# Converting the w_in weights straight into the resident weight slots, and spreading the rest of the conversion over the first tile

## Chip, cores and metric

One Trainium2 chip, all 8 cores, each running the same program on its own share of the batch. The metric is the device time in microseconds of the slowest core for one execution. Lower is better.

## What is computed

A transformer layer on two inputs: per core one sequence of 4096 tokens (`xa`) and two of 2048 tokens (`xb`), each token 2048 wide. Cut to what matters:

```python
h = rms_norm(x, pre_g)
z = h @ w_in                                  # 2048 x 5632
q, k, v, g_attn, u, vg, g_gmlp = jnp.split(z, IN_SPLITS, axis=-1)
a = window_attention(rope(q), rope(k), v, sink) * silu(g_attn)
m = spatial_gating(gelu(u), gelu(vg), ln_g, ln_b, ws, bs) * silu(g_gmlp)
y = jnp.concatenate([a, m], axis=-1) @ w_out  # 2048 x 2048
x = x + rms_norm(y, post_g)
x = x + sigmoid(x @ w_pg) * (p @ w_pe)        # 2048 x 2048, 256 x 2048
```

All inputs are fp32. The matrix products run in bf16, so the weights have to be converted once per execution; `pre_g` is multiplied into the rows of `w_in` on the way.

## The kernel before

**Scheduling by hand.** `build` calls `S.add(engine, fn, reads, writes, dma_key)` in program order (`Sched`, L35). Each engine gets its own operations in exactly that order, with semaphore waits worked out from the read and write tokens. All DMAs are issued by SyncE (SP), so one wait in SP's list holds back every DMA that stands behind it, and likewise on ScalarE (ACT), VectorE (DVE), GpSimd (POOL) and TensorE (PE).

**Setup** (L268 to L315): small parameter loads, masks, the transposed spatial weights `wsT` and `Bias`.

**Phase 0, conversion** (L322 to L377): `conv_jobs` has 42 jobs. 22 are halves of the 11 column pieces of `w_in` (512 columns each), 16 are halves of the 4 pieces of `w_out` and of `w_pg`, 4 are the pieces of `w_pe`. A half is 2 MB of fp32 in (L343), 8 scalings by `gk` on DVE (L364) or ACT (L362), or one cast for the other weights (L354, L352), and 1 MB of bf16 out to a scratch tensor in HBM (L367: `win_s`, `wout_s`, `wpg_s`, `wpe_s`). There are three fp32 staging buffers and three bf16 ones, laid over `ys`, `XH`, `GU` and `NN`. The load of job j+2 is issued before the conversion of job j:

```python
for j in range(len(conv_jobs)):
    if j + 2 < len(conv_jobs):
        conv_in(j + 2)
    conv_do(j)
```

**Tiles.** There are 16 tiles of 4 blocks of 128 tokens (`NB`), plus a neighbour block on each side where the sequence goes on; tile 0 has 5 blocks. `stage0` (L396) loads x block by block into two buffers, computes the norm on ACT and DVE and transposes the result into `hT`. Tile 0's `stage0` stands behind phase 0; those of the later tiles are woven into `piece_pg` of the tile before.

**Plan.** Each tile is a list of pieces. The eleven `w_in` pieces come first, in the order 2 (`piece_kv`), 0 and 1 (`piece_q`), 7 and 8 (`piece_vg`), 3 and 4 (gate, `ga`), 5 and 6 (`u`), 9 and 10 (`gg`), then the spatial products (L683), four of `w_out`, the residual part, four of `w_pg`. A piece's weights are one 2 MB load from scratch into one of two resident slots `wr` (`load_piece`, L459). The loop at the end issues the load of the next piece before the piece itself:

```python
ensure_loaded(pi)
if pi in nxt_real:
    ensure_loaded(nxt_real[pi])
fn(loaded[pi])
```

**Evacuation.** A block of a piece is 16 matmuls into one of 8 PSUM banks taken in turn (`bank`). For q and k, `rope_evac` runs three DVE operations (L498 to L504) and two on POOL, and then PE transposes the result; that transpose is deferred until behind the matmuls of the next block (`run_deferred`), so it stands in PE's order. `piece_vg` evacuates on ACT (L570, L574), and after the second vg piece DVE normalises (L598). The gate pieces evacuate on ACT and carry the attention in hooks: `att_qk` (PE, exp on ACT, mask on POOL) and `att_pv` (PE, then on DVE L659, L663, L664, L667).

Of the kernel before, what the change touches and what calls it, by code (L numbers as in the profile page):

```python
# [9 lines left out]
BF16 = mybir.dt.bfloat16  # L10
AF = mybir.ActivationFunctionType
ALU = mybir.AluOpType
# [139 lines left out]
def build(seqs, rows_a, rows_b, max_ops=None, marks=None):  # L152
# [21 lines left out]
    win_s = nc.dram_tensor("win_s", [11, 128, 8192], BF16).ap()  # L174
    wout_s = nc.dram_tensor("wout_s", [4, 128, 8192], BF16).ap()
    wpg_s = nc.dram_tensor("wpg_s", [4, 128, 8192], BF16).ap()
    wpe_s = nc.dram_tensor("wpe_s", [4, 128, 1024], BF16).ap()

    S = Sched()
    S.group_keys.add("setup")  # L180
    with ExitStack() as st:
        st.enter_context(nc.allow_non_contiguous_dma(reason="tiny per-partition parameter loads"))

        def sb(name, shape, dt):
            return st.enter_context(nc.sbuf_tensor("sb_" + name, shape, dt))
# [8 lines left out]
        XHt = sb("XH", [128, 4096], F32)  # L194
# [3 lines left out]
        ys = sb("ys", [128, 4, 2048], F32)  # L198
# [7 lines left out]
        GUt = sb("GU", [128, 8192], BF16)  # L206
# [3 lines left out]
        NNt = sb("NN", [128, 4096], BF16)  # L210
# [23 lines left out]
        gk = sb("gk", [128, 16], F32)  # L234
        stt = sb("stt", [128, 64], F32)
        wr = sb("wr", [128, 2, 8192], BF16)
        wpe = sb("wpe", [128, 2, 1024], BF16)
        _sf = ys[:, :, :].rearrange("p (s a) c -> p s (a c)", s=2)
        _sb = GUt[:, :].rearrange("p (s c) -> p s c", s=2)
        stg_f = [_sf[:, 0, :], _sf[:, 1, :], XHt[:, :]]  # L240
        stg_b = [_sb[:, 0, :], _sb[:, 1, :], NNt[:, :]]

        psum = [st.enter_context(nc.psum_tensor("ps%d" % i, [128, 512], F32)) for i in range(8)]
        psb = [p[:, :].bitcast(BF16) for p in psum]
        bank_ctr = [0]
# [53 lines left out]
        def f_wsT(e):  # L299
            for h in range(8):  # L300
# [4 lines left out]
              reads=[("ps", k0)], writes=["wsT"])  # L305
        for half in range(2):
# [3 lines left out]
                reads=["ones", "wsT"], writes=[("ps", kk)])  # L310
            for h4 in range(4):
                h = 4 * half + h4
                S.add("dve", lambda e, kk=kk, h=h, h4=h4: e.scalar_tensor_tensor(
                    out=Bias[:, h, :], in0=psum[kk][:, h4 * 128:(h4 + 1) * 128], scalar=lnb[:, h:h + 1],
                    in1=bs_bc[:, h * 128:(h + 1) * 128], op0=ALU.mult, op1=ALU.add),  # L315
                    reads=[("ps", kk), "lnb", ("tmpA", 0)], writes=[("Bias", h)])

        def mark(nm):
            if marks is not None:
                marks.append((nm, len(S.ops)))  # L320
        mark("setup_done")
        conv_jobs = []  # L322
        w_in_v = w_in.rearrange("(kc p) n -> p kc n", p=128)
        w_out_v = w_out.rearrange("(kc p) n -> p kc n", p=128)
        w_pg_v = w_pg.rearrange("(kc p) n -> p kc n", p=128)
        w_pe_v = w_pe.rearrange("(kc p) n -> p kc n", p=128)
        for i in range(11):
            for half in range(2):
                conv_jobs.append((w_in_v[:, 8 * half:8 * half + 8, i * 512:(i + 1) * 512],
                                  win_s[i, :, half * 4096:(half + 1) * 4096], 8, 8 * half, ("win", i)))  # L330
        for (wv, ws_, nm) in ((w_out_v, wout_s, "wout"), (w_pg_v, wpg_s, "wpg")):
            for i in range(4):
                for half in range(2):
                    conv_jobs.append((wv[:, 8 * half:8 * half + 8, i * 512:(i + 1) * 512],
                                      ws_[i, :, half * 4096:(half + 1) * 4096], 8, None, (nm, i)))
        for i in range(4):
            conv_jobs.append((w_pe_v[:, :, i * 512:(i + 1) * 512], wpe_s[i, :, :], 2, None, ("wpe", i)))
        conv_eng = ["dve", "act"]

        def conv_in(j):  # L340
            src, dst, nk, gk0, tok = conv_jobs[j]
            s = j % 3
            S.add("sp", lambda e: e.dma_start(out=stg_f[s][:, 0:nk * 512].rearrange("p (k c) -> p k c", k=nk), in_=src),  # L343
                  writes=[("stgf", s)], dma_key=("cin", s))

        def conv_do(j):
            src, dst, nk, gk0, tok = conv_jobs[j]
            s = j % 3
            eng = conv_eng[j % 2]
            if gk0 is None:  # L350
                if eng == "act":
                    f = lambda e: e.copy(out=stg_b[s][:, 0:nk * 512], in_=stg_f[s][:, 0:nk * 512])  # L352
                else:
                    f = lambda e: e.tensor_copy(out=stg_b[s][:, 0:nk * 512], in_=stg_f[s][:, 0:nk * 512])  # L354
            else:
                def f(e):
                    for kc in range(nk):
                        o = stg_b[s][:, kc * 512:(kc + 1) * 512]
                        i_ = stg_f[s][:, kc * 512:(kc + 1) * 512]
                        sc = gk[:, gk0 + kc:gk0 + kc + 1]  # L360
                        if eng == "act":
                            ins = e.mul(out=o, in_=i_, mul=sc)  # L362
                        else:
                            ins = e.tensor_scalar(out=o, in0=i_, scalar1=sc, scalar2=None, op0=ALU.mult)  # L364
                    return ins
            S.add(eng, f, reads=[("stgf", s), "gk"], writes=[("stgb", s)])
            S.add("sp", lambda e: e.dma_start(out=dst, in_=stg_b[s][:, 0:nk * 512]), reads=[("stgb", s)],  # L367
                  writes=[tok + (j,)], dma_key=("cout", s))

        conv_tok = {}  # L370
        for j, job in enumerate(conv_jobs):
            conv_tok.setdefault(job[4], []).append(job[4] + (j,))
        conv_in(0)
        conv_in(1)
        for j in range(len(conv_jobs)):
            if j + 2 < len(conv_jobs):
                conv_in(j + 2)  # L377
            conv_do(j)

        mark("phase0_done")  # L380
        first_use_extra = {"ys": [("stgf", 0), ("stgf", 1)], "GU": [("stgb", 0), ("stgb", 1)],
                           "XH": [("stgf", 2)], "NN": [("stgb", 2)],
                           "qr": [("qr", 0)], "sg1": [("sg", 0)], "tmpA1": [("tmpA", 0)]}

        tiles = []
# [68 lines left out]
        wr_ctr = [0]  # L454

        def load_piece(src, toks):
            s = wr_ctr[0] % 2
            wr_ctr[0] += 1
            S.add("sp", lambda e: e.dma_start(out=wr[:, s, :], in_=src), reads=toks, writes=[("wr", s)], dma_key=("wr", s))  # L459
            return s  # L460
# [399 lines left out]
        plan = []  # L860
# [52 lines left out]
        nxt_real = {}  # L913
        for a, b_ in zip(real[:-1], real[1:]):
            nxt_real[a] = b_
        loaded = {}

        def ensure_loaded(pi):
            if pi not in loaded:
                loaded[pi] = load_piece(plan[pi][0], plan[pi][1])  # L920

        mark("stage0_done")
        ensure_loaded(real[0])
        for pi, (src, toks, fn) in enumerate(plan):
            mark("plan%d" % pi)
            if src is not None:
                ensure_loaded(pi)
                if pi in nxt_real:
                    ensure_loaded(nxt_real[pi])
                fn(loaded[pi])  # L930
            else:
                fn(None)
# [50 lines left out]
```

How the kernel before makes its waits and increments, by code:

```python
        def run(e, engine):  # L101
            waited = {}
            for op in per_eng[e]:
                need = {}
                for d in op.deps:
                    p = ops[d]
                    if p.dma:
                        s = dsem[p.key]
                        v = dcount[p.key] if p.key in group_keys else p.cnt
                    else:
                        s = esem[p.eng]
                        v = p.cnt
                    k = id(s)
                    if k not in need or need[k][1] < v:
                        need[k] = (s, v)
                for k, (s, v) in need.items():
                    if waited.get(k, 0) >= v:
                        continue
                    waited[k] = v
                    engine.wait_ge(s, v)
                ins = op.fn(engine)
                if op.sig:
                    if op.dma:
                        ins.then_inc(dsem[op.key], 16)
                    else:
                        ins.then_inc(esem[op.eng], 1)
            if e == "sp":
                for k, s in dsem.items():
                    engine.wait_ge(s, dcount[k])
```

## Time and profile before

| what | value |
|---|---|
| time, median of 2 runs | 6196.29 us (5877.95 and 6514.64) |
| profiled execution, own time | 5872.05 us |
| profiled execution, span of the slowest core (core 6) | 5870.5 us |
| spans of the 8 cores | 5848.7 to 5870.5 us |
| PE busy | 5004.0 us (85%) |
| ACT / DVE / POOL busy | 2592.7 (44%) / 2177.7 (37%) / 555.5 (9%) us |
| DMA | 1026.65 MB, mean 175 GB/s |
| mean granted TensorE clock | 0.956 on core 6 |

The two runs shown are far apart; the profiled execution agrees with the shorter one, and everything below is read from the profiled one. The span runs from the first to the last instruction of the core. Busy shares are averages over stages with different limits, so the rows further down are taken by stage. "MB" of a transfer's size is 1024 KB here.

### The profile page before, as it was taken

To read this page: it belongs to the slowest core of one execution; us is meant where nothing else is said; L and a number is where in the kernel's file an instruction comes from. 1 tells how busy PE (TensorE), PEld (TensorE's weight loads), DVE (VectorE), ACT (ScalarE), POOL (GpSimd) and SP (SyncE) were. 2 spreads that over 40 slices of the span, in tenths; PEclk is the share of its full clock that TensorE was granted. 3 is DMA by queue.
4 is the path that set the end of the run, shared out by engine and by line. 5 is a ranking of instruction groups with operands and counts; after the bars stand their busy time and mean duration, and the time that the engine had idled before them with its cause. 6 is when DMAs were issued, how large, how long until landed. Compare 5 with 4: busy or idle time off the path is not lost.

```text
span 5870.5 us, 72101 instructions; the slowest of 8 cores (5848.7 to 5870.5 us)
## 1 busy us (share of the span) xinstructions
PE 5004.0 (85%) x25306; PEld 2383.0 (41%) x25306; DVE 2177.7 (37%) x3633; ACT 2592.7 (44%) x3680; POOL 555.5 (9%) x710
## 2 busy tenths in 40 slices
PE   0009899898989989898998989898998989899898
PEld 0004444444444444444444444444444444444443
DVE  1113424342342444334243434334343433424343
ACT  2224444545344454644434454443445454444543
POOL 0001011010201101020101102010110101011010
PEclk9999999998999989999999999899999989899999
DMA  8984454534445443444544443544444354444433
GB/s 284 323 280 145 155 189 162 175 142 179 158 154 190 163 178 139 179 158 163 187 166 170 158 186 130 180 165 181 165 157 183 130 187 157 168 182 157 183 142 147
DMA packets 157697, 1026.65 MB, mean 175 GB/s; under 512 B 16032, under 2 KB 36768, under 8 KB 85536
## 3 DMA queue, kind: packets, MB, share of 16 engines
q1 hardware_dynamic: 157344, 1022.04, 48.2%
q8 instruction: 210, 3.44, 0.2%
q14 instruction: 143, 1.17, 0.1%
HBM read 913.99 MB, written 108.00 MB: 174 GB/s over the span
## 4 chain that ended last, share of the span: by engine, by line
PE 77%; DMA 7%; DVE 6%; issue 4%; ACT 4%; SPq 1%; DVEq 0%; ACTq 0%
PE ps L483 23%; PE ps L472 20%; PE ps L711 16%; PE ps L818 11%; DMA sb_ys<-w_in 3%; DVE sb_ys L750 3%; DMA sb_XH<-xb 1%; PE ps L643 1%; PE ps L649 1%; PE ps L621 1%; DVE sb_ys L753 1%; PE ps L824 1%; DMA sb_ys<-w_pg 1%; DMA sb_ys<-w_out 1%; DMA sb_XH<-xa 1%
## 5 line engine op out<-in xcount | busy, mean ns | idle before, releaser
L483 PE MATMUL ps<-sb_RB,sb_wr 128*128 128x512 bf16 x6144 | 1370.5, 379 | 0.0
L472 PE MATMUL ps<-sb_wr,sb_RB 128*128 128x512 bf16 x5536 | 1230.0, 379 | 0.0
L818 PE MATMUL ps<-sb_wr,sb_GU 128*128 128x512 bf16 x4096 | 965.7, 391 | 56.5 <-ACT sb_NN L832 56.2
L711 PE MATMUL ps<-sb_wr,sb_XH 128*128 128x512 bf16 x4096 | 919.6, 389 | 58.9 <-DVE sb_XH L697 58.8
L483 PEld LDWEIGHTS ps<-sb_RB,sb_wr 128*128 128x128 bf16 x6144 | 601.2, 98 | 724.9
L472 PEld LDWEIGHTS ps<-sb_wr,sb_RB 128*128 128x128 bf16 x5536 | 532.3, 98 | 599.2 <-issue 2.2
L711 PEld LDWEIGHTS ps<-sb_wr,sb_XH 128*128 128x128 bf16 x4096 | 407.3, 100 | 566.1 <-issue 106.1
L818 PEld LDWEIGHTS ps<-sb_wr,sb_GU 128*128 128x128 bf16 x4096 | 404.8, 100 | 558.6 <-issue 128.4
L717 ACT COPY sb_ys<-ps 128x512 f32<-128x512 f32 x256 | 150.0, 586 | 714.2 <-PE ps L711 714.2
L440 PE MATMUL ps<-sb_ident,sb_hb 128*128 128x128 bf16 x1440 | 99.1, 224 | 410.4 <-ACT sb_hb L431 410.4
L663 DVE RECIPROCAL sb_Rr<-sb_Rr 128x512 f32<-128x512 f32 x128 | 429.2, 3353 | 13.2
L834 DVE TENSOR_TENSOR sb_NN<-ps,sb_NN 128x512 f32<-128x512 f32 x256 | 176.2, 688 | 617.3 <-ACT sb_NN L832 595.3
L768 PE MATMUL ps<-sb_ident,sb_x1b 128*128 128x128 bf16 x1024 | 119.4, 309 | 304.2 <-ACT sb_x1b L757 304.2
L507 POOL TENSOR_TENSOR sb_qr<-sb_ropeA,sb_ropeB 128x256 bf16<-128x256 f32 (+1 forms) x218 | 134.0, 614 | 2558.0 <-DVE sb_ropeB L504 1694.4
L498 DVE TENSOR_TENSOR sb_ropeA<-ps,sb_cs 128x512 f32<-128x512 f32 (+1 forms) x218 | 126.8, 582 | 506.8 <-PE ps L472 272.4
L659 DVE TENSOR_SCALAR sb_Rr<-ps,sb_esink 128x128 f32<-128x128 f32 x512 | 144.2, 344 | 401.2 <-PE ps L649 401.1
L727 DVE TENSOR_REDUCE sb_stt<-sb_stt 128x4 f32<-128x16 f32 x16 | 2.7, 170 | 769.1 <-ACT sb_junk L720 769.1
L440 PEld LDWEIGHTS ps<-sb_ident,sb_hb 128*128 128x128 bf16 x1440 | 91.2, 100 | 432.2 <-issue 412.2
L520 ACT COPY sb_QT<-ps 128x512 bf16<-128x512 bf16 x128 | 75.0, 586 | 399.0 <-PE ps L516 399.0
L628 POOL TENSOR_TENSOR sb_PT<-sb_PT,sb_maskP 128x512 bf16<-128x512 bf16 x122 | 141.9, 1163 | 1152.0 <-ACT sb_PT L624 1152.0
L768 PEld LDWEIGHTS ps<-sb_ident,sb_x1b 128*128 128x128 bf16 x1024 | 104.2, 143 | 317.9 <-issue 317.9
L557 ACT ACTIVATE sb_sg<-ps 128x512 f32<-128x512 f32 x128 | 76.4, 597 | 340.8 <-PE ps L483 334.5
(102 smaller groups left out, 4906.6 us busy)
## 6 DMA issues: line engine op xcount, KB each, us to landing
sb_wr<-win_s SPq DMA_DIRECT2D x176, 2048.0 KB, 7.9
sb_wr<-wout_s SPq DMA_DIRECT2D x64, 2048.0 KB, 8.2
sb_wr<-wpg_s SPq DMA_DIRECT2D x64, 2048.0 KB, 8.0
sb_XH<-xa SPq DMA_DIRECT2D x46, 1024.0 KB, 9.7
sb_XH<-xb SPq DMA_DIRECT2D x44, 1024.0 KB, 10.0
ya<-sb_ys SPq DMA_DIRECT2D x32, 1024.0 KB, 6.4
yb<-sb_ys SPq DMA_DIRECT2D x32, 1024.0 KB, 4.8
sb_ys<-w_in SPq DMA_DIRECT2D x15, 2048.0 KB, 20.5
```

The lines of the kernel that those rows point to most:

```text
L440: ins = e.transpose(out=psb[k][:, c * 128:(c + 1) * 128], in_=hb[:, i, (half * 8 + c) * 128:(half * 8 + c + 1) * 128], identity=ident[:, :])
L472: ins = e.matmul(psum[k][:, 0:ncols], lhsT=hT[:, kc, slot * 128:(slot + 1) * 128], rhs=wr[:, ws, kc * 512 + c0:kc * 512 + c0 + ncols], sta ...
L483: ins = e.matmul(psum[k][:, :], lhsT=wr[:, ws, kc * 512 + cg * 128:kc * 512 + (cg + 1) * 128], rhs=hT[:, kc, hl * 128:hl * 128 + 512], sta ...
L628: S.add("pool", lambda e, jj=jj, m=m: e.tensor_tensor(out=PT[:, ps_, jj, :].rearrange("p (h q) -> p h q", h=4), in0=PT[:, ps_, jj, :].rear ...
L659: ins = e.tensor_scalar(out=Rr[:, rs, h * 128:(h + 1) * 128], in0=psum[kD][:, h * 128:(h + 1) * 128], scalar1=esink[:, 4 * g + h:4 * g + h ...
L663: S.add("dve", lambda e: e.reciprocal(out=Rr[:, rs, :], in_=Rr[:, rs, :]), reads=[("Rr", rs)], writes=[("Rr", rs)])
L711: ins = e.matmul(psum[k][:, :], lhsT=amT[:, fc, b * 128:(b + 1) * 128], rhs=wr[:, ws, fc * 512:(fc + 1) * 512], start=(fc == 0), stop=(fc ...
L717: S.add("act", lambda e, k=k, b=b: e.copy(out=ys[:, b, i * 512:(i + 1) * 512], in_=psum[k][:, :]), reads=[("ps", k)], writes=[("ys", b, i) ...
L750: S.add("dve", lambda e, b=b, yr=yr: e.scalar_tensor_tensor(out=ys[:, b, :], in0=ys[:, b, :], scalar=yr, in1=postg[:, :], op0=ALU.mult, op ...
L768: ins = e.transpose(out=psb[k][:, c * 128:(c + 1) * 128], in_=x1b[:, b % 2, (half * 8 + c) * 128:(half * 8 + c + 1) * 128], identity=ident ...
L818: ins = e.matmul(psum[kA][:, :], lhsT=x1T[:, kc, b * 128:(b + 1) * 128], rhs=wr[:, ws, kc * 512:(kc + 1) * 512], start=(kc == 0), stop=(kc ...
L834: S.add("dve", lambda e, kB=kB, s=s: e.tensor_tensor(out=tmp2[:, s, :], in0=psum[kB][:, :], in1=sig[:, s, :], op=ALU.mult), reads=[("ps", ...
```

## The change

Phase 0 is removed. `stage0` of tile 0 now stands directly behind the setup. The staging is three fp32 buffers `stF` of 1 MB (quarters of a piece) in `ys[:, 0..2]` and two bf16 buffers `stB` of 0.5 MB in `ys[:, 3]`. The jobs are quarters (4 of the 16 row blocks) and not halves.

- `conv_direct(p, slot)` takes the place of the load for tile 0's eleven `w_in` pieces: four loads of fp32 quarters, each scaled by 4 instructions (DVE, ACT, DVE, ACT) directly into the resident slot `wr[:, slot]`, then one 2 MB store of the slot to `win_s` for the later tiles. All four conversions write the one token `("wr", slot)`, so they run one after the other and only once PE has read the slot's last piece.
- `conv_scratch(4)` runs four quarter jobs of `w_out`, `w_pg` or (last) `w_pe` in each of the first nine steps: 36 jobs. Each is a load, a cast and a store, with the load issued in the same call as its own store.
- In step pi of the plan the order is: direct conversion of the next piece, four scratch jobs, then the piece's own function.

```diff
+        stF = [ys[:, 0, :], ys[:, 1, :], ys[:, 2, :]]
+        _yb = ys[:, 3, :].bitcast(BF16)
+        stB = [_yb[:, 0:2048], _yb[:, 2048:4096]]
...
+        def conv_direct(p, slot):
+            for q in range(4):
+                fs = cj[0] % 3
+                cj[0] += 1
+                eng = "act" if cj[0] % 2 == 0 else "dve"
+                S.add("sp", lambda e, fs=fs, q=q: e.dma_start(
+                    out=stF[fs].rearrange("p (k c) -> p k c", k=4), in_=w_in_v[:, 4 * q:4 * q + 4, p * 512:(p + 1) * 512]),
+                    writes=[("stF", fs)], dma_key=("cin", fs))
+                sc = [gk[:, 4 * q + kc:4 * q + kc + 1] for kc in range(4)]
+                S.add(eng, cv_engine_op(eng, wr[:, slot, q * 2048:(q + 1) * 2048], stF[fs], sc),
+                      reads=[("stF", fs), "gk"], writes=[("wr", slot)])
+            S.add("sp", lambda e: e.dma_start(out=win_s[p, :, :], in_=wr[:, slot, :]), reads=[("wr", slot)],
+                  writes=[("win", p, "d")], dma_key=("wout_d", slot))
...
-        for j in range(len(conv_jobs)):
-            if j + 2 < len(conv_jobs):
-                conv_in(j + 2)
-            conv_do(j)
...
+        def conv_scratch(n):
+            for _ in range(n):
+                if not scratch_jobs:
+                    return
+                src, dst, nk, tok = scratch_jobs.pop(0)
+                fs = cj[0] % 3
+                cj[0] += 1
+                bs_ = cj[1] % 2
+                cj[1] += 1
+                eng = "act" if cj[0] % 2 == 0 else "dve"
+                S.add("sp", lambda e, fs=fs, src=src, nk=nk: e.dma_start(
+                    out=stF[fs][:, 0:nk * 512].rearrange("p (k c) -> p k c", k=nk), in_=src),
+                    writes=[("stF", fs)], dma_key=("cin", fs))
+                S.add(eng, cv_engine_op(eng, stB[bs_][:, 0:nk * 512], stF[fs][:, 0:nk * 512], None),
+                      reads=[("stF", fs)], writes=[("stB", bs_)])
+                S.add("sp", lambda e, bs_=bs_, dst=dst, nk=nk: e.dma_start(out=dst, in_=stB[bs_][:, 0:nk * 512]),
+                      reads=[("stB", bs_)], writes=[tok], dma_key=("cout", bs_))
...
         def ensure_loaded(pi):
             if pi not in loaded:
-                loaded[pi] = load_piece(plan[pi][0], plan[pi][1])
+                if pi < 11:
+                    slot = wr_ctr[0] % 2
+                    wr_ctr[0] += 1
+                    conv_direct(win_order[pi], slot)
+                    loaded[pi] = slot
+                else:
+                    loaded[pi] = load_piece(plan[pi][0], plan[pi][1])
...
                 ensure_loaded(pi)
+                if pi in nxt_real and nxt_real[pi] < 11:
+                    ensure_loaded(nxt_real[pi])
+                if pi < 11:
+                    conv_scratch(4)
                 if pi in nxt_real:
                     ensure_loaded(nxt_real[pi])
                 fn(loaded[pi])
```

## Rows read from the trace of the kernel before

**Rows 1.** The page's 40 slices of the span (146.8 us each)

```profile
PE   0009899898989989898998989898998989899898
DMA  8984454534445443444544443544444354444433
GB/s 284 323 280 145 155 189 162 175 142 179 158 154 190 163 178 139 179 158 163 187 166 170 158 186 130 180 165 181 165 157 183 130 187 157 168 182 157 183 142 147
```

**Rows 2.** Busy time by window: PE, PEld, DVE, ACT, POOL, granted clock, DMA, GB/s

```profile
40.00:400.00 360.00, 0.00 (x0) 0.00 (x0) 51.63 (x89) 84.91 (x97) 0.00 (x0) 1.00 0.99 322
...
470.00:600.00 130.00, 130.00 (x631) 60.05 (x630) 51.25 (x80) 61.52 (x93) 28.06 (x32) 1.00 0.38 138
```

**Rows 3.** Chain of waits, 368 to 465 us: start, us, what

```profile
368.92 21.20 DMA sb_ys<-w_pg
...
395.80 8.36 DMA sb_XH<-w_pe
...
406.25 8.72 DMA sb_XH<-xa
415.05 2.01 ACT sb_hb L421 x2
...
451.60 8.48 PE ps L472 x32
460.19 3.45 PE ps L472 x16
```

**Rows 4.** Timeline of SP and of its first waiter, 18 to 46 us

```profile
18.43 0.43 SPq L268 DMA_DIRECT2D sb_sg<-ws  x1
18.90 4.87 SPq L343 DMA_DIRECT2D sb_ys<-w_in  x2
...
27.68 1.28 ACT L294 ACT_TABLE_LOAD   x1 [27.68 <-DMA sb_sg<-ws]
...
34.43 3.26 DVE L364 TENSOR_SCALAR sb_GU<-sb_ys,sb_gk 128x512 bf16<-128x512 f32 x8 [0.67 <-DMA sb_ys<-w_in]
```

**Rows 5.** Transfers by line, whole span: L419 (x, 1 MB), then L459 (pieces, 2 MB)

```profile
L419 SPq DMA_DIRECT2D sb_XH<-xa x46: 327/333/1747, 406.2 to 2801.3; - x46
...
DMA to landing us min/median/max: 4.7/9.9/14.9
...
L459 SPq DMA_DIRECT2D sb_wr<-win_s x176: 319/320/1957, 436.1 to 5681.5; - x176
...
DMA to landing us min/median/max: 7.6/8.0/19.9
```

**Rows 6.** Conversions by line and shape, 0 to 440 us

```profile
L362 ACT ACTIVATE sb_GU<-sb_ys,sb_gk 128x512 bf16<-128x512 f32 x64 | 40.0, 707 | 109.9 <-DMA sb_ys<-w_in 109.9
L352 ACT CAST sb_GU<-sb_ys 128x4096 bf16<-128x4096 f32 x5 | 18.0, 3604 | 79.2 <-DMA sb_ys<-w_pg 49.5 <-DMA sb_ys<-w_out 29.7
L354 DVE CAST sb_GU<-sb_ys 128x4096 bf16<-128x4096 f32 x6 | 13.8, 2294 | 101.9 <-DMA sb_ys<-w_pg 53.1 <-DMA sb_ys<-w_out 48.8
L352 ACT CAST sb_GU<-sb_ys 128x1024 bf16<-128x1024 f32 x1 | 1.0, 1044 | 4.2 <-DMA sb_ys<-w_pe 4.2
```

**Rows 7.** Timeline, 40 to 481 us: a conversion, end of stage 0, one q block

```profile
40.12 5.00 ACT L362 ACTIVATE sb_GU<-sb_ys,sb_gk 128x512 bf16<-128x512 f32 x8 [9.46 <-DMA sb_ys<-w_in]
...
452.02 0.69 DVE L450 COPY sb_RB<-ps 128x1024 bf16<-128x1024 bf16 x1 [4.52 <-ACT sb_RB L450]
...
478.08 0.69 DVE L498 TENSOR_TENSOR sb_ropeA<-ps,sb_cs 128x512 f32<-128x512 f32 x1 [2.28 <-PE ps L472]
...
479.93 0.73 POOL L509 TENSOR_TENSOR sb_qr<-sb_ropeA,sb_ropeB 128x256 bf16<-128x256 f32 x1
...
481.64 3.62 PE L472 MATMUL ps<-sb_wr,sb_RB 128*128 128x512 bf16 x16
```

**Rows 8.** Timeline of DVE, 532 to 553 us: normalisation, then one attention unit

```profile
532.72 3.18 DVE L598 TENSOR_SCALAR sb_NN<-sb_XH,sb_stt 128x1024 bf16<-128x1024 f32 x4 [0.18 <-DVE sb_stt L595]
...
548.59 3.35 DVE L663 RECIPROCAL sb_Rr<-sb_Rr 128x512 f32<-128x512 f32 x1
...
552.84 0.69 DVE L667 TENSOR_TENSOR sb_XH<-sb_tmpA,sb_GU 128x512 bf16<-128x512 f32 x1
```

**Rows 9.** Timeline of PE, 607 to 627 us: the last w_in piece, then spatial

```profile
607.73 17.43 PE L483 MATMUL ps<-sb_RB,sb_wr 128*128 128x512 bf16 x80
625.00 1.95 PE L683 MATMUL ps<-sb_wsT,sb_NN 128*128 128x128 bf16 x32
```

More of the change, by code:

```diff
@@ L237, in build @@
         wpe = sb("wpe", [128, 2, 1024], BF16)
[L238 to L241, printed above, removed]
         psum = [st.enter_context(nc.psum_tensor("ps%d" % i, [128, 512], F32)) for i in range(8)]
@@ L321, in build @@
         mark("setup_done")
-        conv_jobs = []
         w_in_v = w_in.rearrange("(kc p) n -> p kc n", p=128)
@@ L326, in build @@
         w_pe_v = w_pe.rearrange("(kc p) n -> p kc n", p=128)
[L327 to L330, printed above, removed]
+        stF = [ys[:, 0, :], ys[:, 1, :], ys[:, 2, :]]
+        _yb = ys[:, 3, :].bitcast(BF16)
+        stB = [_yb[:, 0:2048], _yb[:, 2048:4096]]
+        cj = [0, 0]
+        conv_tok = {}
@@ new lines, in cv_engine_op, with f @@
+        def cv_engine_op(eng, o, i_, sc):
+            if sc is None:
+                if eng == "act":
+                    return lambda e: e.copy(out=o, in_=i_)
+                return lambda e: e.tensor_copy(out=o, in_=i_)
+            def f(e):
+                for kc in range(4):
+                    oo, ii = o[:, kc * 512:(kc + 1) * 512], i_[:, kc * 512:(kc + 1) * 512]
+                    if eng == "act":
+                        ins = e.mul(out=oo, in_=ii, mul=sc[kc])
+                    else:
+                        ins = e.tensor_scalar(out=oo, in0=ii, scalar1=sc[kc], scalar2=None, op0=ALU.mult)
+                return ins
+            return f
@@ new lines, in conv_direct @@
+        def conv_direct(p, slot):
[11 more added lines that the diff above has]
+                  writes=[("win", p, "d")], dma_key=("wout_d", slot))
+            conv_tok[("win", p)] = [("win", p, "d")]
@@ L331, in build @@
+        scratch_jobs = []
         for (wv, ws_, nm) in ((w_out_v, wout_s, "wout"), (w_pg_v, wpg_s, "wpg")):
             for i in range(4):
-                for half in range(2):
-                    conv_jobs.append((wv[:, 8 * half:8 * half + 8, i * 512:(i + 1) * 512],
-                                      ws_[i, :, half * 4096:(half + 1) * 4096], 8, None, (nm, i)))
+                for q in range(4):
+                    scratch_jobs.append((wv[:, 4 * q:4 * q + 4, i * 512:(i + 1) * 512],
+                                         ws_[i, :, q * 2048:(q + 1) * 2048], 4, (nm, i, q)))
+                    conv_tok.setdefault((nm, i), []).append((nm, i, q))
@@ L336, in build @@
         for i in range(4):
[L337 to L374, printed above, removed]
-        for j in range(len(conv_jobs)):
-            if j + 2 < len(conv_jobs):
-                conv_in(j + 2)
-            conv_do(j)
-        mark("phase0_done")
-        first_use_extra = {"ys": [("stgf", 0), ("stgf", 1)], "GU": [("stgb", 0), ("stgb", 1)],
-                           "XH": [("stgf", 2)], "NN": [("stgb", 2)],
+            scratch_jobs.append((w_pe_v[:, :, i * 512:(i + 1) * 512], wpe_s[i, :, :], 2, ("wpe", i, 0)))
@@ new lines, in build @@
+            conv_tok[("wpe", i)] = [("wpe", i, 0)]
+        for i in range(11):
+            conv_tok[("win", i)] = [("win", i, "d")]
+        def conv_scratch(n):
[15 more added lines that the diff above has]
+                      reads=[("stB", bs_)], writes=[tok], dma_key=("cout", bs_))
@@ L383, in build @@
+        first_use_extra = {"ys": [("stF", 0), ("stF", 1), ("stF", 2), ("stB", 0), ("stB", 1)],
                            "qr": [("qr", 0)], "sg1": [("sg", 0)], "tmpA1": [("tmpA", 0)]}
@@ L916, in build @@
         loaded = {}
+        n_t0 = len(plan) // len(tiles)
+        win_order = [2, 0, 1, 7, 8, 3, 4, 5, 6, 9, 10]
         def ensure_loaded(pi):
             if pi not in loaded:
-                loaded[pi] = load_piece(plan[pi][0], plan[pi][1])
+                if pi < 11:
[3 more added lines that the diff above has]
+                    loaded[pi] = slot
+                else:
+                    loaded[pi] = load_piece(plan[pi][0], plan[pi][1])
         mark("stage0_done")
```

## Prediction

> **What bounds the kernel now.** I read the slices of the page first [rows 1]. PE is idle for three slices and at 8 or 9 tenths from then on; DMA is the reverse, 284 to 323 GB/s in the first three slices and 130 to 190 afterwards. So there are two regimes, and the change touches the first. The windows [rows 2] price it: from 40 to 400 us PE runs nothing, DVE and ACT are busy 51.6 and 84.9 of 360 us, and the DMA engines are at 0.99 with 322 GB/s. Phase 0 is bound by bytes. In the first tile's w_in part (470 to 600) PE is busy in every microsecond and DMA at 0.38. The chain of waits [rows 3] shows the seam: last weights in at 404, first x block issued at 406.3 and landed at 415.0, first real matmul at 451.6. That is 36 us of stage 0 with nothing beside it. Tile 0's w_in pieces then take until the spatial products start at 625.0 [rows 9]. From there on both kernels do the same, so the whole question is: when do tile 0's spatial products start after the change, against 625.0?
>
> **Bytes.** They stay nearly what they were. All of the 78 MB (1024 KB each) of fp32 come in and 39 MB of bf16 go out; only tile 0's 11 loads from scratch (22 MB) fall away, and they were hidden under a busy PE. At 322 GB/s one MB takes 3.26 us. One step of the new loop moves 4 MB in, 2 MB out, and 4 x 1.5 MB of scratch jobs: 12 MB, 39 us if the rings never run dry. They will run dry, and that is the point of my forecast.
>
> **How SP paces a step.** Before, the load of job j+2 is queued ahead of the conversion of job j, so the rings always hold work. In the new scratch job SP's list is load, store, load, store, and each store waits for the cast of its own load. Behind that waiting store stands the next load. So one scratch job is a serial chain: landing, cast, store issue, load issue.
>
> Landing: the quickest 1 MB load took 4.7 us and the quickest 2 MB load 7.6 us [rows 5]. The difference of 2.9 is the second MB, which leaves 1.8 us fixed. With both cores of a pair converting in step I take 3.26 us per MB from phase 0 [rows 2] and keep 2.9 as the low end. A load issued 0.4 us behind a 0.5 MB store lands after 1.8 + 1.5 x 3.26 - 0.4 = 6.3 us. The cast of 2048 columns takes about half of the 4096-column one [rows 6]: DVE 1.2, ACT 1.9, mean 1.6. Two issues and two wake-ups come to 0.6 us (issues 0.43 each, [rows 4], less the overlap already taken off). The sum is 8.4 us per job, 33.7 for four. The first one queues behind the 2 MB store of the slot and not behind 0.5 MB: + 1.5 x 3.26 = 4.9. Scratch part of a step: 38.5 us.
>
> Direct part, if nobody holds it: three loads go out at once, the fourth when the first is converted; the fourth lands after 4.5 MB, 1.8 + 4.5 x 3.26 = 16.5 us, its four ACT scalings take half of 5.00 [rows 7], 2.5, the store's issue and wake-up 0.5: 19.5 us. A free step is 19.5 + 38.5 = 58 us against 39 for the bytes.
>
> **What the engine order adds.** The conversions stand ahead of the piece's evacuations in DVE's and ACT's lists. So the evacuations of piece pi run only when step pi's scratch jobs are done, at the beginning of step pi+1, and the first scaling of that step stands behind them and behind PE's last read of the slot. For a q piece PE gets two blocks ahead, then needs a transpose of a roped block. From the step's start: rope through POOL 2.6 us [rows 7], transpose 0.4, third block 5.0 (after a pause the first two took 8.48 together where one takes 3.45 later [rows 3]), transpose 0.4, fourth block 3.6, its rope on DVE 1.4: 14 us. Then DVE scaling 1.6, issue of the fourth load, landing 1.8 + 3.26 = 5.1, ACT 2.5, 0.6: 24 us where the free value is 19.5. For the kv piece with five blocks the same chain is 17 us, so 27. Second vg piece: ACT gelu and square about 8, table load 1.3, statistics and the 3.18 us normalisation on DVE [rows 8], in all 15.4: 25. With two attention units, each 6 us of DVE (547.4 to 553.5, most of it the 3.35 us reciprocal [rows 8]), a wait for a bank between them: 13, so 23. First vg piece and first gate piece: evacuations end before 10 us, free value.
>
> **The sum.**
> - Start. The setup DMAs stay; ws lands at 27.7 [rows 4]. Behind it in the ring cs (0.4 MB) and the first x block: 32.2. Before, 37.7 us passed from that landing to stage 0's last copy (415.0 to 452.7, [rows 3, 7]): DVE is free at 69.9. The first quarter is scaled by 71.5, the fourth lands at 76.7, ACT ends 79.2.
> - Step 0 converts piece 1 behind a 2 MB store: its first quarter lands at 90.9, its fourth 9.8 later, done at 103.1. With 0.5 and the scratch part: 142.1.
> - Step 1 (after kv) 27 + 38.5 = 65.5; steps 2 and 3 (after q) 62.6 each; step 4 58; step 5 (after the second vg) 63.7; step 6 58; step 7 61.3. Step 8 has the four small w_pe jobs at 5.3 each plus 5.7: 22.8 + 26.7 = 49.5. Step 9 has no scratch jobs: 22.3. The sum from step 1 to 9 is 503.5, the last piece is in its slot at 645.6.
> - The last piece: a bank comes free after the first ACT evacuation, 1.5 us, then four blocks, the first one slow, 5.0 + 3 x 3.6 = 15.8, and 0.7 for waits on banks. Spatial starts at 663.6 where it was 625.0 [rows 9]: **38.6 us later**.
>
> The w_out pieces after it are loaded as before, and tile 1 reads scratch that was stored long ago. Removed and worth nothing: the 22 MB of loads (cover: a PE busy 130 of 130 us [rows 2]). Worth something and already in the sum: stage 0 runs from 32 and not from 415. Profiled execution 5872.05 + 38.6 = **5911 us**. Against the medians: the shorter of the two runs is 5877.95, the other is 6514.64; I forecast beside the shorter.
>
> The ends of the terms. With 2.9 us per MB throughout, the same sum gives 7.6 us (scratch jobs 7.85, free step 53.7), 5880. With every scratch landing at the quickest 4.7 of rows 5 each of the 32 large jobs loses 1.6: 51 less, 5860. With every one at 9.9, the median of those 1 MB loads (taken among other traffic, of which the new step has less), 32 x 3.6 = 115 more, 6026, and with the fourth quarters late as well (7 x 4.8) 6060. The granted clock was 1.00 in phase 0 and in the stretch from 470 to 600 [rows 2], so I give the clock no term.
>
> The Trainium skill, DMA: Bandwidth & Descriptors, section "Rules for kernel authors", says to issue a DMA early, compute, and wait for its semaphore late. Phase 0 kept to this with two jobs ahead and had its engines at 0.99; the scratch jobs of the change don't. By that rule kept, the result would be the first rival's, and by it broken, my sum. The same page, section "Anatomy of one DMA", fits about 2.0 us plus bytes at 436 GB/s for DMAs issued from GpSimd. By that the landing behind a 0.5 MB store would be an estimated 5.2 us, and the sum some 34 us less, 5877; rows 5 agree with its fixed part (1.8) and not with its slope (2.9 us per MB, 362 GB/s), so I don't use it.
>
> **Rivals.**
> 1. The rings stay full after all, and tile 0 is hidden under the conversion. Then 69.9 us of start plus 117 MB x 3.26 = 381 gives 451, plus 18 for the last piece: spatial at 469, 156 us earlier, 5716. For it: the change wants this, and DVE and ACT have room. Against it: SP's order. It decides for this if the DMA share in the 100 to 600 us stretch is above 0.9. Chance 0.07.
> 2. The other side, clearly slower: each scratch load lands at the 9.9 us that 1 MB loads take in the median, because the two cores of a pair burst at the same moment. 36 serial landings turn each extra microsecond into 36. Time 6026 to 6060. It decides for "slower by over 2%" from 2.5 us above my 6.3, that is from 8.8. For it: median and minimum in rows 5 are 5.2 apart. Against: the medians include queueing behind other loads, which my 6.3 already counts. Chance 0.14.
> 3. Same mechanism as mine, quicker landings or a shorter engine chain: within 2%, at no loss or a small gain, 5820 to 5885. For it: the quickest landings of rows 5; against: 322 GB/s was the pace with all cores converting. Chance 0.27.
> 4. My forecast, a loss of 15 to 110 us: 0.52.
>
> **How the numbers follow.** About 2% is what a measurement of this kernel tells from no change, so faster by over 2% is rival 1 and slower is rival 2: 0.07 and 0.14. The rest is 0.79. The range runs from 5830 (part of rival 3) to 6010 (half way into rival 2's reach); outside lie rival 1, most of rival 2, and little else.
>
> **What would show it.** PE should begin its first block near 80 us and then work in bursts with pauses of 30 to 40 us until about 650; DMA share 0.6 to 0.75 between 100 and 600 us, near 200 GB/s; SP waiting for DVE and ACT casts; a scratch load every 8 to 9 us; steps of 58 to 66 us; first L683 at about 664. Wrong would be: a DMA share over 0.9, a step of 45 us or less, PE's w_in blocks without pauses, or time that moves in tiles 1 to 15.

## The result: a small loss, 0.34%

The changed kernel takes 1.0034 times the time of the kernel before (95% interval 1.002 to 1.0049), about 20 us more: clear of zero, and far below 2%. The profiled execution took 5881.81 us, its span is 5880.3 us on core 0. Some executions have one half of the cores (0 to 3 or 4 to 7) or both at a lower clock and take longer; the medians contain them, the ratios do not, and cores are compared below only from halves that kept their clock. The forecast was 5911 against 5872.05, that is 38.6 us or 0.66% more: the sign and the pacing of the conversion hold, and the size is about twice too large, because one term of the sum was wrong (see the part on the prediction).

The page of the changed kernel, its 40 slices (PE busy, granted clock, DMA share, GB/s):

```profile
PE   2423799898989989898998989898998989899898
...
PEclk8766899898999999999999989999999989899999
DMA  5666554535445443444544443444444354454543
GB/s 185 221 215 217 189 176 158 185 129 189 157 165 189 158 173 144 183 158 154 189 169 172 159 182 132 174 169 181 163 158 182 129 187 158 166 182 153 182 145 147
```

Beside [rows 1]: PE is no longer idle for three slices, but works at 2 to 4 tenths for four. DMA fell from 284 to 323 GB/s over three slices to 185 to 221 over four. From the sixth slice on the lines are nearly the same digits. So the exchange is in tile 0, as expected. Here is one step of the new loop in SP's timeline (start us, us, engine, line, output and input):

```profile
141.16 10.45 SPq L348 DMA_DIRECT2D sb_ys<-w_in  x4
160.67 0.34 SPq L354 DMA_DIRECT2D win_s<-sb_wr  x1
161.10 0.39 SPq L381 DMA_DIRECT2D sb_ys<-w_out  x1
173.25 0.34 SPq L386 DMA_DIRECT2D wout_s<-sb_ys  x1
173.68 0.39 SPq L381 DMA_DIRECT2D sb_ys<-w_out  x1
182.02 0.34 SPq L386 DMA_DIRECT2D wout_s<-sb_ys  x1
182.45 0.39 SPq L381 DMA_DIRECT2D sb_ys<-w_out  x1
190.19 0.34 SPq L386 DMA_DIRECT2D wout_s<-sb_ys  x1
190.62 0.39 SPq L381 DMA_DIRECT2D sb_ys<-w_out  x1
199.27 0.34 SPq L386 DMA_DIRECT2D wout_s<-sb_ys  x1
199.70 10.69 SPq L348 DMA_DIRECT2D sb_ys<-w_in  x4
```

The last line is the next step's first load. Each load at L381 follows a store at L386 that waited for the cast of the load before (L348 are the loads of the next piece's quarters, L354 the store of the slot). The scratch jobs begin at 161.10, 173.68, 182.45 and 190.62: 12.6 us for the first, 8.2 to 9.1 for the others. The chain of waits inside the same step shows what a job consists of:

```profile
182.45 6.36 DMA sb_ys<-w_out
188.89 1.24 DVE sb_ys L331
190.16 0.03 issue
190.19 0.34 SPq L386
...
190.62 6.49 DMA sb_ys<-w_out
197.30 1.91 ACT sb_ys L330
```

Landing (from a load's issue to its data's arrival) 6.4, cast 1.24 or 1.91, two issues: forecast 6.3, 1.2 or 1.9, 0.6. The windows of that step and of the whole conversion, with the columns of [rows 2]:

```profile
141.00:200.00 59.00, 19.46 (x88) 8.63 (x86) 10.89 (x25) 10.62 (x15) 4.57 (x9) 0.65 0.66 214
...
100.00:600.00 500.00, 152.28 (x637) 64.76 (x638) 99.69 (x171) 128.54 (x172) 27.67 (x37) 0.65 0.64 213
```

DMA share 0.64 at 213 GB/s where phase 0 had 0.99 at 322 [rows 2]; no engine is busy for a third of the time. The first spatial product is the end of it (PE's timeline):

```profile
625.92 10.52 PE L490 MATMUL ps<-sb_RB,sb_wr 128*128 128x512 bf16 x48 [0.92 <-DVE sb_tmpA L671]
636.27 1.95 PE L690 MATMUL ps<-sb_wsT,sb_NN 128*128 128x128 bf16 x32
```

636.3 on core 0, against 625.0 on core 6 before [rows 9]; forecast 663.6. Over the eight cores the start of the spatial products is 617.8 to 626.5 before (median 624.0) and 632.4 to 637.9 after (median 635.3): 11.3 us later. From there to the end it is 5245.5 us before (5870.5 less 625.0) and 5244.0 after (5880.3 less 636.3); the medians over the eight cores are 5236.7 and 5238.7. The rest of the kernel neither gains nor loses more than 2 us.

Of the 20 us in the ratio the profiles thus place 11 in tile 0 and 2 behind it. The other 7 are not placed: the two profiled executions themselves are only 9.8 us apart, less than the 12 us of the interval's lower end.

### The profile page after: what moved, and what is told of

It is laid out like the page before. It is cut to its first block, busy times and chain, and to the rows that moved or that the text cites. A ratio compares the mean times of both kernels' runs of the same rounds, so it can differ in the third digit from the quotient of the medians.

```text
span 5880.3 us, 72209 instructions; the slowest of 8 cores (5865.1 to 5880.3 us)
## 1 busy us (share of the span) xinstructions
PE 5026.4 (85%) x25306; PEld 2386.3 (41%) x25306; DVE 2183.6 (37%) x3641; ACT 2593.7 (44%) x3688; POOL 555.0 (9%) x710
## 4 chain that ended last, share of the span: by engine, by line
PE 73%; DMA 9%; DVE 7%; ACT 5%; issue 5%; SPq 1%; DVEq 0%; ACTq 0%; POOL 0%; POOLq 0%
PE ps L490 21%; PE ps L479 19%; PE ps L718 15%; PE ps L825 11%; DVE sb_ys L757 3%; DMA sb_ys<-w_in 2%; DMA sb_ys<-w_out 2%; DMA sb_ys<-w_pg 2%; DMA sb_XH<-xa 1%; PE ps L656 1%; PE ps L650 1%; PE ps L628 1%; DVE sb_ys L760 1%; PE ps L831 1%; DMA sb_XH<-xb 1%
## 5 line engine op out<-in xcount | busy, mean ns | idle before, releaser
L841 DVE TENSOR_TENSOR sb_NN<-ps,sb_NN 128x512 f32<-128x512 f32 x256 | 176.2, 688 | 617.8 <-ACT sb_NN L839 586.9
L839 ACT ACTIVATE sb_NN<-ps 128x512 f32<-128x512 f32 x256 | 144.1, 597 | 162.2 <-PE ps L825 161.1
L428 ACT ACTIVATE sb_hb<-sb_XH 128x2048 bf16<-128x2048 f32 x90 | 172.7, 1919 | 56.1 <-DMA sb_XH<-xb 25.9
```

The lines of the kernel that those rows point to most:

```text
L428: S.add("act", lambda e, i=i, s=s: e.activation(out=hb[:, i, :], in_=xh[:, i, :], func=AF.Square, accum_out=col(C_SSQX + s)), reads=[("xh" ...
L839: S.add("act", lambda e, kA=kA, s=s: e.activation(out=sig[:, s, :], in_=psum[kA][:, :], func=AF.Sigmoid), reads=[("ps", kA)] + pr, writes= ...
L841: S.add("dve", lambda e, kB=kB, s=s: e.tensor_tensor(out=tmp2[:, s, :], in0=psum[kB][:, :], in1=sig[:, s, :], op=ALU.mult), reads=[("ps", ...
```

## Experiments

Below, "spatial" is the start of the first spatial product in tile 0, median of the eight cores unless a core is named. All times are relative to the kernel before. The rings are the queues that SP's issues fill and the DMA engines empty.

**1. Which engine casts last (`swap`, `swap2`, `after2`).** The steps after kv and q took 58.5, 58.1 and 58.7 us where I had forecast 65.5, 62.6 and 62.6. DVE's timeline in the changed kernel says why:

```profile
130.57 1.23 DVE L331 CAST sb_ys<-sb_ys 128x2048 bf16<-128x2048 f32 x1 [15.77 <-DMA sb_ys<-w_out]
131.71 0.42 DVE L505 TENSOR_TENSOR sb_ropeA<-ps,sb_cs 128x256 f32<-128x256 f32 x1
...
149.48 1.68 DVE L339 TENSOR_SCALAR sb_wr<-sb_ys,sb_gk 128x512 bf16<-128x512 f32 x4 [1.92 <-DMA sb_ys<-w_in]
```

The rope evacuation starts at 131.7, right behind DVE's own last cast. The step's last cast is ACT's, at 138.8, and DVE doesn't wait for it. The last evacuation ends at 147.6, and the scaling at 149.48 waits for the DMA only, so the evacuations are off the path. The experiment exchanges the engines of the scratch casts and nothing else:

```diff
-                eng = "act" if cj[0] % 2 == 0 else "dve"
+                eng = "dve" if cj[0] % 2 == 0 else "act"
```

> Only the engines of the 36 scratch casts are exchanged: ACT, DVE, ACT, DVE in each step and not DVE, ACT, DVE, ACT. Theory A (DVE's evacuations begin when DVE's last cast of the step is done, one whole job of 8.4 us before the step's last cast, and that is why steps 1 to 3 took 58 us and not 63 to 65): with DVE casting last, the first scaling of the steps after kv and q comes at 24 to 27 us and not 19.5, so these three steps get 4 to 7 us longer, the first spatial product comes 10 to 25 us later than 636.3, and the time rises by 0.2 to 0.4%. Theory B (the evacuations never stood on the path, my error was in the landings): spatial within 4 us of 636.3 and no change in time.

> The changed kernel as it is, beside the next one on the same chip. All theories: a profile with the first spatial product within 3 us of 636, time 1.002 to 1.005 of the kernel before. If instead spatial stands still and the time moves, something outside tile 0 differs.

> The exchanged cast engines again, beside the changed kernel. Theory A (DVE's evacuations begin with DVE's own last cast, one job before the step ends): the fourth direct quarter of the steps after kv and q is stored 24 to 26 us after the first load of the step, not 19.5; spatial 12 to 25 us behind the changed kernel's, time 0.2 to 0.4% above it. Theory B (evacuations not on the path): no difference over 4 us in spatial.

Measured: 1.0051 (1.0035 to 1.0067) and 1.0043 (1.0018 to 1.0068), beside 1.0034 for the changed kernel. These intervals overlap, so the times don't decide. `after2` gave no ratio; on cores 4 to 7 of its profile spatial is at 636.3 to 642.5, where the first has 632.4 to 637.9. The profile of `swap` is left aside (6453.5 us). That of `swap2` decides, on cores 0 to 3. These are core 0's timelines of DVE, SP and PE:

```profile
141.39 1.23 DVE L331 CAST sb_ys<-sb_ys 128x2048 bf16<-128x2048 f32 x1 [15.62 <-DMA sb_ys<-w_out]
142.54 0.42 DVE L505 TENSOR_TENSOR sb_ropeA<-ps,sb_cs 128x256 f32<-128x256 f32 x1
...
157.63 1.94 DVE L339 TENSOR_SCALAR sb_wr<-sb_ys,sb_gk 128x512 bf16<-128x512 f32 x4
...
143.12 16.90 SPq L348 DMA_DIRECT2D sb_ys<-w_in  x4
167.59 0.34 SPq L354 DMA_DIRECT2D win_s<-sb_wr  x1
...
651.57 1.95 PE L690 MATMUL ps<-sb_wsT,sb_NN 128*128 128x128 bf16 x32
```

The rope evacuation now stands behind the step's last cast. The first scaling comes 14.5 us into the step (8.3 before), right behind the last evacuation and with no wait for the DMA. The direct part of the step after kv takes 24.5 us (143.1 to 167.6) and not 19.5, and on cores 1 to 3 it takes 25.2 to 25.8 and not 19.0 to 19.7. Spatial is at 651.6 and not 636.3 on core 0, 15.3 us later; on cores 0 to 3 together it is at 651.6 to 661.7 and not 633.2 to 637.4, 15 to 25 us later. Theory A stands: the order of the casts moves the end of the conversion. My forecast had priced the kernel as if DVE cast last.

**2. Loads two jobs ahead (`ahead`).** Same jobs, same order, same engines; a load is issued before the conversion of two jobs earlier, as phase 0 had done:

```diff
+                while jl[0] <= min(j + LA, len(jobs) - 1):
+                    l = jl[0]
+                    jl[0] += 1
...
+                    S.add("sp", lambda e, fs=l % 3, src_=src_, nk_=nk_: e.dma_start(
+                        out=stF[fs][:, 0:nk_ * 512].rearrange("p (k c) -> p k c", k=nk_), in_=src_),
+                        writes=[("stF", l % 3)], dma_key=("cin", l % 3))
```

Here `jobs` is the changed kernel's sequence as one list, j the job that is converted next, and LA is 2.

> The same jobs in the same order on the same engines, but each load is issued two jobs ahead of its conversion, so the rings hold work while SP waits to store. Theory A (the serial chain landing, cast, store, next load in SP's list sets the pace of 58 us a step against 39 for the bytes): DMA share in the conversion rises from 0.64 to 0.8 or more, a step takes 44 to 50 us, spatial starts at 530 to 560 and not 636, the time falls by 75 to 105 us, to 0.983 of the changed kernel. Theory B (the pace is what the HBM gives while two cores of a pair burst, landings only grow when more is queued): share and GB/s stay near 0.64 and 213, step 55 us or more, time within 15 us. Theory C (evacuations behind the casts hold the slot, and the loads don't matter): step 52 us or more, gain under 40 us.

Measured: 0.9852 (0.9833 to 0.9872). Spatial lies at 497 to 543, median 522, 113 us before the changed kernel's and mostly earlier than the 530 to 560 expected. The window on core 4, the slowest:

```profile
100.00:500.00 400.00, 147.91 (x618) 63.81 (x631) 95.95 (x165) 123.63 (x165) 27.84 (x36) 0.69 0.91 262
```

Share 0.91 and 262 GB/s where it was 0.64 and 213. A step on that core is about 47 us (stores of the resident slot issued at 103.0, 149.1, 196.2, 243.2). Nothing was taken off any engine; only SP's list was put in another order. This is theory A, and theory B (the pace is the memory's) falls. The spread of the cores, up to 46 us, is new, and its cause stays open; from 100 to 480 us the share is 0.89 to 0.91 on every core, at 262 to 284 GB/s.

**3. Jobs spread over the blocks (`block`), and both together (`both`).** In `block` two jobs stand behind the matmuls of each of the first four blocks of a piece, one quarter of the next piece and one scratch job:

```diff
-            jobs += d_jobs[k] + ss
+            for x in range(4):
+                jobs.append(d_jobs[k][x])
+                if ss:
+                    jobs.append(ss[x])
...
             run_deferred()
+            tick()
```

`tick` runs two jobs of the list, at most eight for each piece.

> No load is issued ahead, but the jobs are spread over the piece: behind the matmuls of each of the first four blocks stand one quarter of the next piece and one scratch job (on DVE and on ACT), so no evacuation stands behind eight conversions. Theory A (SP's chain): a pair of jobs is 12 to 13 us, a step 54 to 57 us, spatial 10 to 35 us earlier than 636, PE without the pauses of 40 us but at the same mean share. Theory C (engine order is the bound): step near 45 us, gain 90 us or more.

> Loads two jobs ahead and jobs spread over the blocks. Theory A: the conversion is bound by bytes again, DMA share over 0.9 and over 300 GB/s between 100 and 450 us, a step 39 to 43 us, spatial at 480 to 510, time 125 to 155 us under the changed kernel, near 0.975. Theory B (bursts): no better than the changed kernel by more than 20 us. A clock theory beside both: if the granted clock of 0.65 in the conversion comes from PE's pauses and not from its total work, it stays under 0.8 here only if pauses remain between blocks.

`block` gave 0.9998 (0.9986 to 1.001), spatial 629, 6 us earlier than the changed kernel's and not the 10 to 35 expected. A pair took 11 to 14 us. So the place of the evacuations, and the order of the loads that comes with it, is worth little by itself: theory C falls as the main cause. `both` gave 0.9776 (0.9756 to 0.9795), spatial 486 to 506, median 498. It is `block` with the loads issued two jobs ahead and nothing else changed, and that alone is worth 131 us (629 to 498). Its window on core 3:

```profile
100.00:450.00 350.00, 166.50 (x638) 67.36 (x638) 108.74 (x216) 114.22 (x119) 28.11 (x36) 0.73 1.00 291
```

And PE's groups by line and shape in the same window:

```profile
L507 PE MATMUL ps<-sb_wr,sb_RB 128*128 128x512 bf16 x288 | 80.3, 446 | 37.4 <-DVE sb_wr L339 37.4
L519 PE MATMUL ps<-sb_RB,sb_wr 128*128 128x512 bf16 x256 | 68.2, 429 | 69.8 <-DVE sb_wr L339 69.8
```

The DMA engines are full again, at 290 to 300 GB/s over the eight cores and not at the 300 and more expected, and a step is 43 us (stores of the slot issued at 118.1, 160.7 and 204.1). PE's idle time ends on the scaling into the slot, which itself waits for the load. The conversion is bound by bytes, and tile 0's PE work is hidden under it. With the loads ahead, spreading the jobs is worth 24 us (522 to 498); without them, 6. Once the rings have work to hold, the engine order begins to matter. The clock theory stays open: the granted clock is 0.71 to 0.73, and pauses between PE's blocks remain (8.5 and 4.6 us on core 3, at 93 and 107 us), but PE is also busy for less than half of the stretch.

**4. Stage 0 alone (`hoist`, `first`).** The kernel before with one part of the change. The third fp32 buffer moves over weight slot 1, to leave `XH` to x:

```diff
-        stg_f = [_sf[:, 0, :], _sf[:, 1, :], XHt[:, :]]
+        stg_f = [_sf[:, 0, :], _sf[:, 1, :], wr[:, 1, :].bitcast(F32)]
```

In `hoist` each of the five blocks of stage 0 stands ahead of one of the first conversion jobs; in `first` all of stage 0 stands ahead of the first weight load.

> The kernel before, with one part of the change alone: tile 0's stage 0 no longer stands behind phase 0 but is woven into its first jobs (the third fp32 buffer lies over weight slot 1 and not over XH). Nothing else is overlapped. If stage 0's exposed 47 us are paid back less the 5 MB of x that now queue with the weights (16 us) and the piece loads (10 us) that stand bare, spatial starts at 600 to 612 and not 625, 13 to 25 us earlier. If this part were the whole of what the change gains, the rest of the change would be a loss of about 30 us; the changed kernel's 11 us loss is then the sum of the two.

> The kernel before, with tile 0's stage 0 wholly ahead of phase 0, as the change has it (third fp32 buffer over weight slot 1). Nothing is overlapped with PE. What the change's order does alone: the first weight load is issued near 50 us and not at 18.9, 31 us later, and the seam of 45.4 us between the first x load (406.2) and the first real matmul (451.6) shrinks to one piece load of 10 us. Sum: first real matmul at 445 to 452, spatial 618 to 626, time within 7 us of the kernel before. Against this, if stage 0's place were worth the 36 us that the chain shows for it, spatial would be at 589.

`hoist` missed: 1.0033 (1.0005 to 1.0062), spatial 651 and not 600 to 612. Its first windows show the reason (core 2):

```profile
20.00:100.00 80.00, 7.62 (x58) 5.79 (x58) 12.22 (x34) 24.34 (x27) 0.00 (x0) 1.00 0.69 217
100.00:200.00 100.00, 3.73 (x32) 3.25 (x32) 14.87 (x38) 35.25 (x50) 0.00 (x0) 1.00 0.83 270
```

The first x block queues in the rings behind 4 MB of weights (issued at 22.4, ACT can start on it at 44.9), ACT waits for it, the conversion stands behind ACT's wait, and SP's next load behind the conversion. The rings ran dry, at 0.69 and 0.83. I had counted the bytes of x and not the waits.

`first` came out as expected: 0.9994 (0.9978 to 1.001), spatial 622, first real matmul (core 7) at

```profile
450.21 8.94 PE L465 MATMUL ps<-sb_wr,sb_RB 128*128 128x512 bf16 x32 [381.56 <-DMA sb_wr<-win_s]
```

where it was 451.6 [rows 3]. The 36 us of the chain that stage 0 fills in the kernel before are not worth 36 us: put in front, stage 0 delays the first weight load from 18.9 to 52.5.

**5. The fastest version (`best`, `best2`).** `both`, and in addition the first piece's four quarters woven into stage 0, with three weight loads behind the first x block:

```diff
-        stage0(tiles[0])
+        for s_i, f_ in enumerate(stage0(tiles[0], as_list=True)):
+            pb_ = f_()
+            if pb_ is not None:
+                pb_()
+            if 1 <= s_i <= 4:
+                run_jobs(1)
```

> Loads two jobs ahead, jobs spread over the blocks, and in addition the first piece's four quarters woven into tile 0's stage 0, so the DMA engines don't idle while ACT normalises. Theory A (bytes bound the conversion): the first piece is in its slot near 65 us and not 80, everything after moves by as much, spatial at 488 to 497 against 506, time 8 to 18 us under the kernel with ahead and blocks together, near 0.975 of the kernel before. If it doesn't move, the rings were not idle in that stretch or ACT's order takes it back.

> The fastest version again, for its interval and an undisturbed profile: spatial 488 to 494 on every core, DMA share 0.97 or more from 120 to 440 us at 285 to 300 GB/s, time 0.973 to 0.977 of the kernel before. If the gain were from the chip and not from the kernel, the ratio would fall outside 0.970 to 0.980.

Measured: 0.9749 (0.9692 to 0.9805), then 0.9776 (0.9751 to 0.9801). In `best2` spatial is at 478 to 492, median 486, 12 us before `both`. That gain is seen in the profiles; in the times it isn't resolved from 0.9776 of `both`. Two expectations missed: five cores are earlier than 488, and on core 3 the first piece is in its slot at 74.5 and not near 65 (80.1 in `both`). The windows on core 3:

```profile
120.00:440.00 320.00, 155.62 (x602) 63.33 (x602) 103.43 (x201) 111.96 (x117) 27.38 (x32) 0.74 1.00 304
20.00:70.00 50.00, 7.80 (x61) 6.01 (x62) 9.37 (x28) 26.03 (x27) 0.00 (x0) 1.00 0.68 226
```

The start still leaves a third of the DMA engines' time unused. The order of waits is the same as in `hoist`, but no run tests that it is the cause here. Either version beats both kernels, by some 130 us against before and 150 against the changed one.

## Why the prediction was right or wrong, step by step

- **Where to look.** Right. Tile 0 decides; the time behind spatial is 5245.5 and 5244.0 us.
- **Bytes stay, the rings run dry.** Right, and shown by `ahead`: share 0.64 as it is, 0.91 with the loads two jobs ahead. I had named 0.6 to 0.75 and near 200 GB/s; it was 0.64 and 213.
- **The scratch chain.** Right: landing 6.3 forecast, 6.36 and 6.49 in the step shown. The scratch part of steps 1 and 2 was 39.0 us (160.67 to 199.70) and 37.9 (219.92 to 257.78), forecast 38.5 with the store's issue before it.
- **The start and step 0.** Forecast end of step 0 at 142.1, measured 141.16.
- **What the engine order adds.** This is the step that failed. I wrote that "the evacuations of piece pi run only when step pi's scratch jobs are done". That is true of ACT, which casts last. DVE casts the third job and is free one job, 8 to 9 us, earlier, and PE with it. The chain of 24 to 27 us had therefore run down to the free 19.5 after kv, and to 20.2 and 20.8 after q. `swap2` makes my assumption true and gets 24.5, 24.2 and 24.3 for these three.
- **What that is in the sum.** Steps 1 to 9 took 476.7 us (141.16 to the last slot store at 617.85) against 503.5, 26.8 less. The direct parts are 21.3 of it (186.0 against 207.3), the scratch parts 5.5. The three direct parts after kv and q are 14.6 (60.6 against 75.2), and `swap2` shows the cause of these. The step after the second vg piece is 3.2 (22.0 against 25.2), for another reason: ACT does cast last there, but the normalisation on DVE was over 12.4 us into the step and not 15.4. The step with w_pe is 3.4 (19.4 against 22.8), and no run looks into it.
- **The last piece.** 18.4 us (617.85 to 636.27), forecast 18.0. With the start 0.9 early, the steps 26.8 shorter and this piece 0.4 longer, spatial comes 27.3 us before my 663.6, and the loss is 11.3 and not 38.6.
- **No term for the clock.** The granted clock in the conversion was 0.65, so I was wrong to read 1.00 from [rows 2], where PE is either idle or busy throughout, and carry it over. The sum did price a slow first block after a pause (5.0 us; 5.5 to 6.4 after kv and q). That was off the path in these steps: after kv the last evacuation ended at 147.6 and the load landed at 149.4.
- **Rival 1** (rings stay full, 5716) was the right picture of what such a change can bring, in another order of SP's list: `both` and `best` came to 0.9776 and 0.9749, with spatial at 498 and 486 where the rival had 469. **Rival 2** (landings of 9.9 us) did not occur: the median of all 36 scratch loads was 6.2. The longest, 11.0, is that of a first one, which queues behind the 2 MB store as priced.

**Where the expected gain went.** Hiding tile 0's 173 us of w_in work and stage 0 under the conversion was possible, and PE did overlap with it. It was given back by the conversion itself, which went from 322 to 213 GB/s because SP waits for each cast before it issues the next load. Of the parts: stage 0 ahead alone is worth 2 us (`first`, 624 to 622), the overlapped conversion with the serial chain loses 13, and with the chain undone it gains 124 (622 to 498).

## What to carry to other kernels

When transfers, waits and issues share one in-order list, overlapping a phase with compute can be worth nothing, as here, if the new list issues a load only behind the store of the job before: keep the look-ahead that the separate phase had, and check that the DMA share holds. When conversions and evacuations share engines, ask for each engine which of its own operations is the last ahead of the evacuation; the end of the whole group is the wrong mark. A stretch that the chain shows as exposed is worth only what its new place doesn't delay: stage 0's 36 us were worth 2.

## What the hardware showed that I had not expected

**The granted clock fell in a stretch of light work.** The kernel before shows 1.00 where PE is busy in every microsecond [rows 2]. The changed kernel, with PE at work for 152 of 500 us in bursts, shows 0.65 as the mean, between the two levels of 1.2 and 2.4 GHz. After a pause the first block is slow and the next is at pace again (PE's timeline, just before step 3 of the changed kernel begins at 257.8):

```profile
252.01 6.06 PE L479 MATMUL ps<-sb_wr,sb_RB 128*128 128x512 bf16 x16
...
258.13 3.62 PE L479 MATMUL ps<-sb_wr,sb_RB 128*128 128x512 bf16 x16
```

The windows of the pause before it, of the slow block and of the two behind it, on the same core:

```profile
211.00:250.00 39.00, 0.00 (x0) 0.00 (x0) 5.30 (x9) 7.01 (x9) 0.03 (x1) 0.56 0.61 218
252.00:258.00 6.00, 6.00 (x21) 2.30 (x19) 0.90 (x3) 2.61 (x3) 1.40 (x2) 0.59 0.44 160
258.00:265.00 7.00, 7.00 (x40) 3.37 (x39) 2.71 (x6) 1.43 (x3) 2.81 (x4) 1.00 0.83 208
```

The clock is near the lower level in the pause and for most of the slow block, and at the upper one behind it. Each restart costs 1.5 to 2.8 us of PE here. So the mean clock of the page, 0.926 against 0.956, says nothing about the tiles behind: there (700 to 5800 us) it is 0.95 in both.

The 1.00 that the kernel before shows for its first 400 us, with PE idle, should not be read the same way. It shows 1.00 also where the first two blocks took 8.48 us together and the next 3.45 [rows 3]:

```profile
451.00:455.00 4.00, 4.00 (x16) 1.72 (x15) 0.69 (x1) 0.85 (x1) 0.00 (x0) 1.00 0.82 328
455.00:460.00 5.00, 5.00 (x26) 2.29 (x25) 1.15 (x4) 0.00 (x0) 0.87 (x2) 1.00 0.00 0
```

Up to there the granted clock of this profile doesn't fit the pace of the matmuls.

**Full DMA engines at different rates.** Phase 0 moves 322 GB/s at share 0.99 [rows 2]; `both` moves 291 at share 1.00 and `best2` 304 at 1.00, both on core 3. The loads are 1 MB and not 2, their rows in HBM the same 2 KB, and the scratch stores half as large. Which of these, or the two cores of a pair getting out of step, makes the 6 to 10% was not tried.
